# Hybrid decoder step: paged-cache samples interleaved with attention pairs, gate projections moved behind them

### What is the reference?

```python
h = x @ w_in       # q latent, kv latent, rope key, retention q/k/v/gate, branch gates ga and gb (1024 columns each)
# prompt: per head, causal softmax over 528 positions
s = qn @ k_nope.T + qr @ k_rope.T
p = softmax(where(causal, s * scale, -inf)); A = p @ v
# samples: queries absorbed into the latent space, keys and values are the cached pages
q_abs = einsum('bthn,chn->bthc', q_nope, w_uk)
s_past = einsum('bthc,bsc->bhts', q_abs, c_past) + einsum('bthr,bsr->bhts', q_rope, kr_past)
p = softmax(concat([s_past, s_new]) * scale)
o_lat = p[..., :past] @ c_past + p[..., past:] @ c_new;  A = o_lat @ w_uv
# merge
m = sigmoid(ga) * (A @ w_attn_out) + sigmoid(gb) * (B @ w_ret_out)
mix = m @ w_o
...
```

### What does the change do?

The ten parts (units) of each sample's work become fillers between the attention steps on TensorE, VectorE and ScalarE; 75 of the 80 units stand within the four pairs. The gates no longer stand there: they run behind, each gate slot followed by its merge slot, with their results kept on chip; the store to DRAM and the read back are gone, and the input is read back from DRAM and split again for them. All samples' weighed pages accumulate in PSUM bank 3 and both halves of the scores in bank 0. Pages have 18 homes instead of three to four buffers of eight. The scaling of the probabilities by the inverse sum, and the copies of queries, keys, values and attention outputs, move from VectorE to ScalarE. The sample queries of all heads are projected once at the start. The program has no loop over pairs any more; it is unrolled.

```diff
+        def units(p, at_):
+            if p == 0:
+                n, before = (0, 0, 1, 1, 1, 1, 2, 1, 2, 1, 2, 2, 1), 0
+            else:
+                n, before = (1, 2, 3, 1, 1, 2, 1, 2, 1, 2, 1, 2, 1), 15 + 20 * (p - 1)
+            before += sum(n[:at_])
+            return range(before, before + n[at_])
+        UNITS = 10
+        AFTER_PAIRS = range(75, UNITS * DEC)
...
@@ GpSimd
+            def gather(b, c):
+                g = b * NCH + c
+                if g >= NH_PG:
+                    pool.wait_ge(S["pv_chunk"], g - NH_PG + 1)
+                if g >= 11:
+                    pool.sem_inc(S["go_on"])
+                    pool.wait_ge(S["page_turned"], g - 10)
+                chunk(b, c)
...
@@ ScalarE
+            def normalise(s):
+                t, hh = divmod(s, 2)
+                act.wait_ge(inverted.sem, inverted.after())
+                r, w = tile_cols(t)[1], score_width(t)
+                at_ = 16 * hh
+                nc.scalar.activation(EX[0:r, hh, 0:w], EX[0:r, hh, 0:w], ACT.Copy, scale=SMX[0:r, at_ + 7:at_ + 8]
+                                     ).then_inc(S["probs_ready"], 1)
...
@@ VectorE
-                V.tensor_scalar(EX[0:r, hh, 0:w], EX[0:r, hh, 0:w], SMX[0:r, at_ + 7:at_ + 8], None, ALU.mult
-                                ).then_inc(S["probs_ready"], 1)
+            def sample_dve(j):
+                b, u = divmod(j, UNITS)
+                par, more = b % 2, b + 1 < DEC
+                if u == 0:
+                    turn_chunk(b, 6)
+                if u == 1:
+                    if b >= 2:
+                        latent_out(par, b - 2)
+                    turn_chunk(b, 7)
+                if u == 3 and b:
+                    inv_sum(1 - par)
+                if u == 8:
+                    scores_back(par, b)
+                if u == 9:
+                    max_rows(par)
+                if more and 3 <= u < 7:
+                    turn_chunk(b + 1, u - 3)
+                if more and u == 7:
+                    turn_rope(b + 1)
+                if more and u >= 8:
+                    turn_chunk(b + 1, u - 4)
...
+                for s in range(2 * NT):
+                    now = units(p, 3 + s)
+                    for j in now[:1]:
+                        sample_dve(j)
+                    if s + 2 < 2 * NT:
+                        maxima(s + 2)
+                    for j in now[1:]:
+                        sample_dve(j)
+                    if s + 2 < 2 * NT:
+                        invert_sums(s + 2)
...
@@ TensorE
-                for s in range(2 * NT):
-                    turn_probs(s)
-                    gate(3 + s // 2, range(4 * (s % 2), 4 * (s % 2) + 4))
-                    pe.wait_ge(probs_back.sem, probs_back.after())
-                    if s + 2 < 2 * NT:
-                        scores(s + 2)
-                    if s % 2:
-                        last = weigh(s // 2)
+                for s in range(2 * NT):
+                    now = units(p, 3 + s)
+                    turn_probs(s)
+                    for j in now[:1]:
+                        sample_unit(j)
+                    pe.wait_ge(probs_back.sem, probs_back.after())
+                    if s + 2 < 2 * NT:
+                        scores(s + 2)
+                    if s % 2:
...
+                        last = weigh(s // 2)
...
+                    for j in now[1:]:
+                        sample_unit(j)
...
+            def sample_unit(j):
+                b, u = divmod(j, UNITS)
+                par = b % 2
+                if u == 0:
+                    pe.wait_ge(q_staged.sem, q_staged.after())
+                    score_half(b, 0, range(4))
+                if u == 1:
+                    score_half(b, 0, range(4, 9))
+                    if b >= 2:
+                        latent_turn(b - 2)
+                if u == 2 and b:
+                    sum_spread(1 - par)
...
+                    weigh_chunk(b - 1, 0)
+                    weigh_chunk(b - 1, 1)
+                if u == 3:
+                    score_half(b, 1, range(4))
+                if u == 4:
+                    score_half(b, 1, range(4, 9))
+                if u == 5 and b:
+                    weigh_chunk(b - 1, 2)
                     weigh_chunk(b - 1, 3)
+                if u == 6:
+                    pe.wait_ge(parts.sem, parts.after())
...
+                    turn_parts(0)
+                    turn_parts(1)
+                if u == 7:
+                    score_new(b)
+                    if b:
+                        weigh_chunk(b - 1, 4)
+                if u == 8:
+                    max_turn(par)
+                    if b:
+                        weigh_chunk(b - 1, 5)
+                        weigh_chunk(b - 1, 6)
+                if u == 9:
+                    max_spread(par)
+                    if b:
+                        weigh_chunk(b - 1, 7)
...
+            for p in range(4):
+                attn_pair(p)
+            for j in AFTER_PAIRS:
+                sample_unit(j)
...
+            for n in range(N_MIX, N_O, 2):
+                if n > N_MIX:
+                    for m in range(2):
+                        gate_tile(n, m)
                 for m in range(2):
-                    merge_tile(n, m)
+                    merge_tile(n + 1, m)
```

More of the change, by code:

```diff
@@ L268, in build @@
[L268 to L271, removed]
+        (QN, MR, TQ, UQ, UK), e2 = plan(
+            0, ("q_lat", [P, 3, COLS]), ("mla_rope", [P, COLS]), ("rope_tmp", [P, 2, COLS]), ("w_uq", [P, 3, 2, P]),
+            ("w_uk", [P, 2, P]))
@@ new lines, in build @@
+        HOMES = ([in_weights(1, 0, j)[:] for j in range(2)] + [PGA[:, j] for j in range(6)]
+                 + [in_weights(kind, par, j)[:] for kind, par in ((2, 0), (0, 1), (1, 1), (2, 1), (0, 0)) for j in range(2)])
+        NH_PG = len(HOMES)
+        def page(b, c):
+            return HOMES[(b * NCH + c) % NH_PG]
+        XT = at("x_T", 0, [P, KT, LCOLS])
+        (BH, BL, AH, AL), _ = plan(e2, ("ret_hi", [P, 4, LCOLS], F32R), ("ret_lo", [P, 4, LCOLS], F32R),
+                                   ("attn_hi", [P, 4, LCOLS], F32R), ("attn_lo", [P, 4, LCOLS], F32R))
@@ L354, in build @@
             sem(n)
[L355 to L359, removed]
+        s_pg = [sem(f"pages_landed{j}") for j in range(NH_PG)]
         S = sems
@@ L387, in build @@
         LIVE_A, LIVE_B = slice(0, LT0 + 2 * P), slice(LT0 + 2 * P, LCOLS)
-        MERGE_PAIR = [(0, 1, 2, 0, 1, 3, 2, 0)[q] for q in range(8)] + [(1, 3, 2, 0)[q % 4] for q in range(8)]
-        O_BANK = (2, 6, 4, 0)
+        GATE_PAIR, MERGE_PAIR = (2, 3), (1, 0)
+        O_BANK = (4, 6, 2, 0)
         O_ORDER_B = (6, 7, 4, 5, 2, 3, 0, 1)
@@ L532, in _ @@
             head_weights(0)
+            sp.wait_ge(S["final_state_stored"], 16 * RH)
+            for k in range(3):
+                src = w_uq[:, k]
+                sp.dma_start(UQA[k][:, :, 0:QD_], src[:, :, 0:QD_]).then_inc(S["q_all_landed"], 16)
+                sp.dma_start(UQA[k][:, :, QD_:QD_ + 16], src[:, :, QD_ - 16:QD_]).then_inc(S["q_all_landed"], 16)
+                sp.dma_start(UQA[k][:, :, QD_ + 16:P], src[:, :, NOPE:NOPE + 16]).then_inc(S["q_all_landed"], 16)
             def store(dst, src):
@@ L545, in _ @@
[L545 to L552, removed]
@@ new lines, in _ @@
+            out_stored.add(7)
+            sp.wait_ge(S["v_full"], 4)
+            sp.wait_ge(S["q_taken"], 8)
+            sp.dma_start(XT[:], xT_scr).then_inc(S["y_back"], 16)
+            for jj in range(4):
+                for i, (off, w_m) in enumerate(((OFF_GB, w_ro), (OFF_GA, w_ao))):
+                    n = N_MIX + 4 * jj + 2 * i
+                    c0 = 2 * jj * P
+                    if n == N_MIX:
+                        sp.wait_ge(S["pv_chunk"], 48)
+                    cols_slot(n, w_in, off + c0, off + c0 + P)
+                    if n == N_MIX:
+                        sp.wait_ge(S["pv_chunk"], 54)
+                    cols_slot(n + 1, w_m, c0, c0 + P, 4)
@@ new lines, in attn_pair @@
+            def attn_pair(p):
+                for j in units(p, 0):
+                    sample_act(j)
+                for hh in range(2):
+                    act.wait_ge(q_full.sem, q_full.after())
+                    nc.scalar.activation(two(QT[0:64, hh, :]), pair(2 + hh, 0, 64), ACT.Copy).then_inc(S["pair_copied"], 1)
+                act.wait_ge(k_full.sem, k_full.after())
+                for hh in range(2):
+                    last = nc.scalar.activation(two(KTB[0:64, hh, :]), pair(2, 64 * hh, 64 * hh + 64), ACT.Copy, scale=SCALE)
+                last.then_inc(S["pair_copied"], 1)
+                act.wait_ge(v_full.sem, v_full.after())
+                nc.scalar.activation(VB[0:META, 0, :], PS[0:META, 7, 0:P], ACT.Copy)
+                nc.scalar.activation(VB[:, 1:NT, :], PS[:, 6, :].rearrange("p (t c) -> p t c", t=4), ACT.Copy
+                                     ).then_inc(S["pair_copied"], 1)
+                if p == 0:
+                    spread_query()
```

(241 more changed lines are left out.)

775 lines of the change are left out of this document (260 added, 515 removed).

### Where does the old version spend its time?

One profiled execution on the slowest core, in us unless ns is written; L12 is line 12 of the kernel. 1 busy time (PEld: TensorE's weight loads), 2 busy tenths in 40 slices (PEclk: granted clock), 3 DMA queues, 4 the chain that ended last, 5 costly groups with the idle time before them and its releaser, 6 DMA issues.

```text
span 1017.5 us, 22630 instructions
## 1 busy us (share of the span) xinstructions
PE 964.2 (95%) x9310; PEld 897.9 (88%) x9310; DVE 665.9 (65%) x1054; ACT 385.7 (38%) x857; POOL 69.2 (7%) x76
## 2 busy tenths in 40 slices
PE   3999999999999998789899999999999999999995
PEld 3899999978889897666589999999999999999995
DVE  7558556665655556989746668697773335777567
ACT  4423432325151515233322412566651124565331
POOL 0000000000000022766200000000000000000000
PEclk9999999999999999799999999999999999999998
DMA  9513454213324325999463744214333332332643
GB/s 258 170 56 74 124 136 113 74 44 83 85 63 109 106 92 164 384 387 382 171 212 104 253 125 124 80 49 121 82 93 94 98 102 71 113 94 64 185 122 122
DMA packets 179381, 136.89 MB, mean 135 GB/s; under 512 B 19219, under 2 KB 163448, under 8 KB 179032
## 3 DMA queue, kind: packets, MB, share of 16 engines
q1 hardware_dynamic: 166442, 93.47, 32.9%
q0 software_dynamic: 10368, 37.75, 10.0%
q10 hardware_dynamic: 2502, 4.68, 1.3%
HBM read 124.17 MB, written 11.80 MB: 134 GB/s over the span
## 4 chain that ended last, share of the span: by engine, by line
PE 79%; DVE 11%; issue 4%; ACT 3%; DMA 1%; ACTq 0%; DVEq 0%; POOL 0%; POOLq 0%
PE PS L1990 34%; PE PS L2218 8%; PE PS L2667 8%; PE PS L2729 6%; PE PS L2001 3%; PE PS L2445 3%; PE PS L2562 3%; PE PS L2390 3%; DVE w_lo L1202 2%; PE PS L2255 1%; ACT p_sample L949 1%; PE PS L2244 1%; PE PS L2232 1%; PE PS L2316 1%; DVE y_tok L1710 1%
## 5 line engine op out<-in xcount | busy, mean ns | idle before, releaser
L1202 DVE TENSOR_TENSOR w_lo<-w_raw,w_hi 128x2048 fp32r<-128x2048 f32 (+3 forms) x65 | 125.9, 1936 | 60.7 <-ACT w_hi L680 49.2
L1990 PE MATMUL PS<-x_hi,w_hi 128*128 128x262 f32 (+1 forms) x744 | 162.7, 290 | 2.8 <-DVE x_lo L1249 1.4
L1990 PE MATMUL PS<-x_lo,w_hi 128*128 128x262 f32 (+1 forms) x744 | 158.8, 285 | 0.0
L1990 PE MATMUL PS<-x_hi,w_lo 128*128 128x262 f32 (+1 forms) x744 | 158.5, 284 | 0.0
L680 ACT ACTIVATE w_hi<-w_raw 128x2048 fp32r<-128x2048 f32 (+3 forms) x59 | 94.5, 1602 | 145.9 <-PE PS L1990 88.4
L1990 PEld LDWEIGHTS PS<-x_hi,w_hi 128*128 128x128 f32 x744 | 119.4, 189 | 6.0 <-issue 2.4
L1990 PEld LDWEIGHTS PS<-x_lo,w_hi 128*128 128x128 f32 x744 | 118.9, 189 | 0.0
L1990 PEld LDWEIGHTS PS<-x_hi,w_lo 128*128 128x128 f32 x744 | 118.7, 189 | 0.0
L2218 PE MATMUL PS<-x_hi,w_hi 128*128 128x262 f32 (+1 forms) x256 | 78.0, 305 | 0.0
L631 POOL DMA_INDIRECT pages_c<-in_cache_kv_latent_dram,page_rows x48 | 46.5, 969 | 400.7 <-DVE w_uk_T L1508 369.3
L2218 PE MATMUL PS<-x_lo,w_hi 128*128 128x262 f32 (+1 forms) x256 | 72.8, 285 | 0.0
(11 more groups left out here) (380 smaller groups left out, 2293.0 us busy)
## 6 DMA issues: line engine op xcount, KB each, us to landing
w_raw<-in_w_ffn_in_dram SPq DMA_DIRECT2D x44, 512.0 KB, 4.7
w_raw<-in_w_in_dram SPq DMA_DIRECT2D x37, 512.0 KB, 6.6
w_raw<-in_w_ffn_out_dram SPq DMA_DIRECT2D x28, 320.0 KB, 3.8
w_raw<-in_w_o_dram SPq DMA_DIRECT2D x12, 512.0 KB, 5.3
w_raw<-in_w_ffn_out_dram SPq DMA_DIRECT2D x16, 384.0 KB, 3.9
gate_scratch<-gate_out ACTq DMA_DIRECT2D x8, 524.0 KB, 3.7
gates<-gate_scratch SPq DMA_DIRECT2D x8, 524.0 KB, 9.1
x_T_scratch<-x_sum_T SPq DMA_DIRECT2D x1, 2144.0 KB, 7.5
```

The source lines that it names most:

```text
L1202: V.tensor_tensor(WL[:, par, 0:nk], RAW[:, par, 0:nk], WH[:, par, 0:nk].bitcast(F32), ALU.subtract).then_inc(s_wsplit, 1)
L1990: last = T.matmul(PS[:, bank, 0:n], w[:, par, k, m * P:(m + 1) * P], x[:, k0 + k, half * n:(half + 1) * n], start=start and k == 0 and w i ...
```

### How fast was the old version?

| what | value |
|---|---|
| measured time, median of 3 runs | 1021.61 us (1018.27 to 1027.15) |
| the profiled execution's own time | 1019.31 us |
| its span in the profile | 1017.5 us |
| TensorE (PE) busy | 964.2 us, 95% |
| VectorE (DVE) busy | 665.9 us, 65% |
| ScalarE (ACT) busy | 385.7 us, 38% |
| page gathers (software queue) | 37.75 MB of 136.89 MB |
| mean granted TensorE clock | 0.987 |

### What did the forecast say?

The prediction took TensorE as the limit where the change acts: 1021.6 us, less at best 25 us (sample-stage idle time 19, clock 6), plus 10 us given back for sample handoffs, gives 1006 us, range 988 to 1030.

### Faster or slower?

The kernel now needs 6.5% more time.

The changed kernel took 1090.54 us (median of 10 runs, 1081.91 to 1095.66), the kernel before 1023.49 us beside it: ratio 1.0645, 95% interval 1.0603 to 1.0687, so 67 us slower. The profiled execution took 1088.65 us, its span is 1086.9 us, the mean granted clock 0.952.

What follows compares the result with a forecast made beforehand.

Steps and rivals of the forecast that it cites:

- 92 us of gate matmuls: All 768 gate matmuls, which stood as filler in the attention pairs, counted as 92 us of TensorE work.
- the pairs ... hold about 95 us of their own: Attention pairs from 214 to 401 us, without their gate matmuls: about 95 us of their own.
- The sum of 191 us for pairs and samples: Pairs' own 95 us plus some 96 us of sample work, used as filler in place of gates.
- I give back 10 us: Softmax steps of the pairs: 10 us added for sample units' own handoffs and narrow matmuls that cannot be split.
- The clock term: Sample stage: at full clock its first 39 busy us would shrink by up to 17%, 6 us more gained.
- 96 us of sample work equal to 92 us of gates: In the pairs, some 96 us of sample work serves as filler where 92 us of gates stood.
- Row scaling moves to ScalarE ..., which offsets little on the path: Softmax row scaling, 7.2 us per two pairs, moves to ScalarE, as do copies; little offset on the path.
- The slower case that it named: In-order VectorE, turning pages between maxima, holds forty softmax steps 1 us longer each: 40 us, 1037 us; slower 0.19.
- 92 + 58 us of the forecast's rows: Gates run dense behind the pairs: 92 us of gate matmuls, and dense merging's 485 matmuls in 58 us.

### Why was the prediction wrong?

**The main cause.** The gates cost nothing where they stood. Four attention pairs with all 92 us of gate matmuls (by the forecast's count) between their softmax steps took 187 us; the changed kernel's pairs with nothing between the steps took 231 us in its own order and 211 us in an order near that of before. From the third pair's first scores to the fourth's it was 48.7 us with the gates and 48.5 us bare in that order. Taking the gates out therefore shortened nothing and put 94 us more of dense work behind (150 us of gates and merging, where merging took 56). In return the sample work, placed into the pairs, brought pairs and samples from 306 us down to 276 only. 94 - 30 is the 64 us that the stretch lost; the kernel is 67 us slower (1090.5 against 1023.5 us, ratio 1.0645); the other 3 us lie ahead of the stretch.

**The step that failed: "the pairs ... hold about 95 us of their own".** It subtracted 92 us of gate matmuls from the pairs' 187 us and took the rest for the pairs' time. It is TensorE's work. Their time is the chain from scores through mask, maximum, exponential, inverse sum, scaling and copying back to the next scores, ten steps a pair of 2.1 to 5.8 us each in a bare pair of the changed order, and some 24 us from a pair's last scores to the first of the next. In the kernel before TensorE was busy 184 of the pairs' 187 us, and that row couldn't tell how long the chain would be without the filler. The sum of 191 us for pairs and samples (95 and 96) was a sum of work; measured were 256 us and 15 more for the last sample alone.

**"I give back 10 us" for handoffs.** The allowance was 76 us too small: pairs and samples took 271 us (276 less the last 5, in which merging had begun) against 191 - 6 + 10 = 195. The trace shows two forms of it. TensorE idled 49 us, 41 of them in the pairs (3 before). And its work, 191 us by the forecast, kept it busy 222 us, at a granted clock of 0.86 in the pairs (1.00 before). The clock term had been counted as a gain of 6 us, from the samples' first 49 us at 0.83; it became a loss.

**Fillers with waits of their own.** The forecast set 96 us of sample work equal to 92 us of gates. Gate matmuls wait for nothing in the pair. In the changed kernel's pairs 9.1 us of TensorE's waits were for the maxima of the samples' scores and 3.3 us for what is made of them; and ScalarE and VectorE, which serve the chain, got the samples' exponentials, copies and page turns in the same instruction lists. Interleaving still paid much against samples behind bare pairs (1090.5 against 1212.6 us, of which TensorE waited 51 us for the samples' maxima alone); it was the exchange with the gates that lost.

**"Row scaling moves to ScalarE ..., which offsets little on the path".** Right about the engine: with the exponentials moved behind the copying back, as in the kernel before, scaling on VectorE or on ScalarE took 1064.0 and 1064.3 us. Missed was the order that came with it. The changed kernel has ScalarE do the exponential and scaling of step s+2 ahead of copying back step s+1; the kernel before had the exponential of step s+1 there. So the next scores wait for a whole softmax. With that order alone undone the kernel took 1064.3 us: 26 of the 67 us. The full diff shows it, and the prediction didn't read it. The 41 us left are the exchange itself: in the better order pairs, samples and the start of merging took 231 + 20 = 251 us where they took 306, and gates and merging 149 where merging took 56, so 55 us were gained for 93 lost, with the 3 us ahead on top.

**The slower case that it named.** 40 steps held 1 us longer each, 1037 us, was the right kind of loss, too small, and blamed on page turns. A page turn stayed at 1.2 us, 26 us went away with another order of the softmax parts, and the pairs took 231 us with the sample units taken out of them.

**What held.** Gates and merging behind the pairs run dense: 150 us for 92 + 58 us of the forecast's rows, clock 1.00. Page transfers no longer fill the DMA engines (share 0.48 over the pairs; 0.97 in the samples' first 49 us before), and the samples' sum no longer keeps TensorE waiting in the pairs. Neither made up for the loss.

**What stays open.** The run with filler added to the changed kernel (48 us of independent work for 16 us of time, clock of the pairs from 0.86 to 0.94) shows that waits and clock go together, not what each is worth. In the better order the pairs took 231 us with the sample units and 211 us without, so 75 units added 20 us there; how much of that is their handoffs wasn't measured apart. The last sample alone took 15 us, 7.7 of them a wait for VectorE's part of its maximum; this was seen in the trace and not tested. No run put the gates back into the changed kernel's pairs, and the copies that moved to ScalarE weren't moved back.

### What carries over to other kernels?

Before moving independent matmuls out of a stretch where TensorE is fully busy, write down the stretch's dependency chain from one step's first instruction to the next, over all engines, in rows; the stretch will take at least the longer of that chain and TensorE's remaining work. If the chain is the longer, exchange the filler only for one that waits for as little, and keep copies that free the next matmul ahead of later work in an in-order engine's list. The cheap test is the bare stretch: run it once with its fillers put behind.

### What did the runs show of the hardware?

More work made the kernel faster: 40 times six matmuls, about 60 us, put into the bare pairs took 24.5 us off (1212.6 to 1188.1 us), with the clock of the pairs at 0.91 instead of 0.63. At the lower of the clock's two levels, 1.2 GHz, small matmuls take nearly twice as long as at 2.4 GHz. The score matmul of a 400-column step took 1.70 us in the bare pairs (granted clock 0.50 over it) and 0.94 us with the filler (1.00). Sixteen of the samples' score matmuls took 1.94 us (0.50) or 1.08 us (1.00) within the changed kernel. (The profile lists each of these matmuls as two records.) The rows of the run with filler in the bare pairs, then of the changed kernel:

```profile
355.47 0.94 PE L2241 MATMUL PS<-k_heads,q_heads 96*128 96x400 f32 x2 [0.15 <-ACT probs_T L856]
...
338.80 1.94 PE L2360 MATMUL PS<-pages_T,q_blocks 128*32 128x128 f32 x32
...
369.93 1.08 PE L2360 MATMUL PS<-pages_T,q_blocks 128*32 128x128 f32 x32
```

In the bare pairs the granted clock was 0.63 while TensorE counted as busy for 160.5 of 231 us and went idle before nearly every step's scores. The Trainium skill ("TensorE: Matmul & The Clock Gate", Part 1) says that the array's clock stands at half rate unless recent activity releases it; the bare pairs, at 0.63 without filler and 0.91 with it, agree.
